# State tails kept by row and turned 96 to 128 columns at a time, and the last output formed from turned f and x with one scale per token

## The chip, the cores and the metric

The kernel runs on one core of one Trainium2 chip. Times are device microseconds of that core, from one profiled execution where a trace is read and as a median of runs where a time is compared. TensorE (PE) multiplies and transposes, its weight loads are shown apart (PEld), VectorE (DVE) and ScalarE (ACT) work elementwise, GpSimd (POOL) does small copies and issues DMAs, SyncE (SP) issues the large ones.

## What is computed

One inference step of a two-layer decoder trunk: 256 prompt tokens and 8 decoding samples, 264 tokens in all, model width 2048. Layer 0 is a recurrent block (causal convolution of width 4 and RG-LRU), layer 1 is latent attention over pages; behind each comes a gated MLP whose gate branch has a causal convolution of width 3.

```python
def conv_ffn(xn, buf0, w_g, w_u, cw, cb, w_d):
    gc, new_buf = causal_dwconv(xn @ w_g, buf0, cw, cb)
    h = jax.nn.gelu(gc, approximate=True) * (xn @ w_u)
    return h @ w_d, new_buf
...
    f, fb = conv_ffn(rms_norm(x, g[2]), ffn_buf0[l], ...)
    new_ffn_buf.append(fb)
    x = x + rms_norm(f, g[3])
```

Besides x (y_p for the prompt, y_s for the samples) the step returns states: the last gate columns of each MLP (p_ffc, s_ffc), the last inputs of the recurrent convolution (p_rgc, s_rgc), the last hidden state (p_h, s_h), and the new latent and key rows (p_kv, s_kv, p_kr, s_kr).

## The kernel before

Everything lies turned on the chip: a tile is 128 features by 264 tokens, x is 16 such tiles (x[:, k, :]). Weights stream from memory through eight raw slots in chunks of 512x256. ScalarE copies each chunk to a high half (hi, line 779), VectorE subtracts it to a low half (lo, line 1169), and TensorE forms three products per 128x128 block (lines 1825 to 1827). A group is a pair of output tiles of one or four chunks, accumulated in two of four banks acc; VectorE copies or scales it out (counted by the semaphore acc_read), and a group waits until the group two before it is out.

Outputs leave by rows, so tiles have to be transposed. The list `plan` holds units: `mid` has 26, of which 20 are four tiles of a tail with 9 to 11 columns each (4 of rg_tail, 4 of h_tail, 12 of ff_tail of layer 0) and 6 are latent and key rows; `end` has 24, twelve of ff_tail of layer 1 and twelve of x (per 512 features: two of 128 tokens, one of 8). For a unit, `turn_out` has TensorE transpose its tiles into a bank mis (line 2048), `rows_out` has ScalarE copy the bank to a row slot (line 1013), and `send` issues the DMAs (line 458), from GpSimd for mid and from SyncE for end. The tails themselves are small GpSimd copies of the last columns of gs or f, made while the layers run (lines 668, 689, 720).

The middle units lie between the twelve query groups (chunks C_UQ on, one chunk per group, 24 matmuls): two ahead of the first group, then two behind each. VectorE does there, group by group: lo of the chunk four ahead, the copy of the finished group, and one item of `latent_keys` (sums, key rotation, the reciprocal and scaling of the latent, its low half) or two rotations `rope`. Behind group 1 TensorE forms a sum over features (row_sum, line 1927) from VectorE's ssum, and behind groups 3, 6 and 9 two rotation products (line 2064). Then come eight groups on w_uk, whose chunks are also transposed (raw, line 2107); they start once all middle units are copied.

The end: the last projection of the MLP is eight groups of four chunks. `block_end` collects squares of f and the sum; TensorE spreads the sum over all features by a product with ones (lines 1903, 1905), ScalarE takes the root of 128x264 (line 813), VectorE the reciprocal rf of 128x264 (line 1211). `block_sum` scales f by rf (lines 1442, 1451) and adds it, times the norm's weight, to x (line 1447), tile by tile; then TensorE transposes x, four tiles at a time. Units of ff_tail fill TensorE and ScalarE meanwhile.

Of the kernel before, what the change touches and what calls it, by code (L numbers as in the profile page):

```python
# [29 lines left out]
ds = bass.ds  # L30
# [113 lines left out]
def build(nc, I, O):  # L144
    with ExitStack() as ctx:
# [34 lines left out]
        spare = sb("spare", [P, 4], F32)  # L180
        rg_at = at[0]
# [99 lines left out]
        yrows = sb("yrows", [P, 4, 512], F32, h_at)  # L281
# [4 lines left out]

        pT_ps, o_ps = (mis[2], acc[1]), (acc[3], mis[3])
# [102 lines left out]
        s.out_rows = sem("out_rows")  # L390
        s.shifted = sem("shifted")
# [10 lines left out]
        def out_plan_mid():  # L402

            for g in range(KT // 4):
                yield [rg_tail[:, 4 * g + k, :] for k in range(4)], 3 + NB, [
                    (O["p_rgc"][0, 0, :, 512 * g:512 * g + 512], 0, 3),
                    (O["s_rgc"][0, :, 2, 512 * g:512 * g + 512], 3, NB)]
            for g in range(KT // 4):
                yield [h_tail[:, 4 * g + k, :] for k in range(4)], 1 + NB, [
                    (O["p_h"][0, :, 512 * g:512 * g + 512], 0, 1),  # L410
                    (O["s_h"][0, :, 512 * g:512 * g + 512], 1, NB)]
            yield from out_plan_ff(0)

        def out_plan_ff(l):
            for g in range(FT // 4):
                yield [ff_tail[:, 4 * g + k, :] for k in range(4)], 2 + NB, [
                    (O["p_ffc"][l, 0, :, 512 * g:512 * g + 512], 0, 2),
                    (O["s_ffc"][l, :, 1, 512 * g:512 * g + 512], 2, NB)]

        def out_plan_c():  # L420
            for t in range(2):
                yield [cT[:, k, t * P:(t + 1) * P] for k in range(LT)], P, [
                    (O["p_kv"][0, t * P:(t + 1) * P, :], 0, P)]
            yield [cT[:, k, S:T] for k in range(LT)], NB, [(O["s_kv"][:, 0, :], 0, NB)]
            for t in range(2):
# [3 lines left out]
        def out_plan_y():
            for g in range(KT // 4):  # L430
                for t in range(2):
                    yield [x[:, 4 * g + k, t * P:(t + 1) * P] for k in range(4)], P, [
                        (O["y_p"][0, t * P:(t + 1) * P, 512 * g:512 * g + 512], 0, P)]
                yield [x[:, 4 * g + k, S:T] for k in range(4)], NB, [
                    (O["y_s"][:, 0, 512 * g:512 * g + 512], 0, NB)]

        mid = list(out_plan_mid()) + list(out_plan_c())
        end = list(out_plan_ff(1)) + list(out_plan_y())
        plan = mid + end

        def sent(n):

            first = 0 if n < len(mid) else len(mid)
            sems = s.end_sent if first else s.mid_sent
            k = (n - first) % 4
            return sems[k], sum(16 * len(plan[m][2]) for m in range(first + k, n + 1, 4))

        def row_slot(n):
            return rows[:, n % 4, :] if n < len(mid) else yrows[:, (n - len(mid)) % 4, :]

        def row_width(tiles):
            return sum(t.shape[0] for t in tiles)

        def send(engine, n):

            engine.wait_ge(s.out_rows, n + 1)
            for dst, r, m in plan[n][2]:
                engine.dma_start(dst, row_slot(n)[r:r + m, 0:row_width(plan[n][0])]).then_inc(sent(n)[0], 16)

        def row_bank(n):  # L460

            return mis[n % 2] if n < len(mid) else mis[(n - len(mid)) % 3]
# [47 lines left out]
        def _(sp):  # L510
# [113 lines left out]
            for n in range(len(plan) - 4, len(plan)):  # L624
                sp.wait_ge(*sent(n))

        MID_STALL = 2

        def mid_with(e):
            rest = len(mid) - MID_STALL
            return range(MID_STALL + rest * e // 12, MID_STALL + rest * (e + 1) // 12)


        @block.gpsimd
        def _(pool):
# [74 lines left out]
            def ffn(l, cs0, cw0):  # L712
                with pool.Fori(0, SECTIONS) as sec:
                    with pool.Fori(0, 8) as i:
# [5 lines left out]
                        pool.tensor_copy(ff_tail[:, ds(sec * 16 + i * 2, 2), :], gs[:, :, S - 2:T])\  # L720
# [22 lines left out]
            ffn(1, CS_FFN1, 32)  # L743
            squares(3, G_END - KT // 2)
# [25 lines left out]
        def _(act):  # L770
# [45 lines left out]
            def ramp(n, base, xt, sq_to, c0):  # L816
# [13 lines left out]
                split(c0 + 7)  # L830

# [175 lines left out]
            def rows_out(n):  # L1007
                act.wait_ge(s.out_turned, n + 1)
                if 4 <= n < len(mid) or n >= len(mid) + 4:
                    act.wait_ge(*sent(n - 4))  # L1010
                tiles, m, _ = plan[n]
                w = row_width(tiles)
                act.activation(row_slot(n)[0:m, 0:w], row_bank(n)[0:m, 0:w], ACT.Copy).then_inc(s.out_rows, 1)

            for n in range(MID_STALL):
                rows_out(n)
# [1354 lines left out]
```

## Time and profile before

| | us |
|---|---|
| median of three runs | 2520.66 (2520.55 to 2521.44) |
| the profiled execution | 2521.58 |
| its span, first to last instruction | 2519.9 |
| TensorE busy, share of the span | 2450.5, 97% |
| VectorE | 1586.3, 63% |
| ScalarE | 1104.8, 44% |
| GpSimd | 202.4, 8% |
| mean granted TensorE clock | 0.991 of full |

The span leaves out 1.68 us of the profiled execution. Busy TensorE time is modelled ends of pipelined matmuls, so it says where TensorE works without gaps, not how fast; the distance from start to start of its instructions says what one of them costs.

### The profile page before, as it was taken

How to read it: one execution, taken by the hardware profiler on the slowest of the kernel's cores; microseconds unless marked ns; L12 is line 12 of the kernel's file. 1: busy time of each engine (PE TensorE's matmuls, PEld its weight loads, DVE VectorE, ACT ScalarE, POOL GpSimd, SP SyncE). 2: the span in 40 equal slices, each digit the busy share in tenths (PEclk: the TensorE clock that was granted, in tenths of full speed). 3: DMA queues.
4: the chain of work that ended last, by engine and by line, in shares of the span. 5: the costliest groups of instructions: out<-in, count | busy, mean ns of one | idle time of the engine just before them, and what ended most of it. 6: DMA issues, size and time to landing. Idle time of an engine off the chain costs nothing.

```text
span 2519.9 us, 53929 instructions
## 1 busy us (share of the span) xinstructions
PE 2450.5 (97%) x20287; PEld 2381.8 (95%) x20287; DVE 1586.3 (63%) x2707; ACT 1104.8 (44%) x1567; POOL 202.4 (8%) x331
## 2 busy tenths in 40 slices
PE   6999999999999999999899999999999999999998
PEld 5999999999999999999897768999999999999997
DVE  4888568664566546664885546487654666456654
ACT  4378444343344334443653334354443444334434
POOL 1010120000000000002032300200000000000011
PEclk9999999999999999999999989999999999999999
DMA  6554655655565555555455512546555556555552
GB/s 223 167 176 142 192 159 160 190 178 181 175 188 178 184 180 178 176 187 179 122 158 185 190 51 88 180 138 190 178 187 179 180 170 191 181 175 183 183 184 72
DMA packets 428658, 425.80 MB, mean 169 GB/s; under 512 B 29116, under 2 KB 416276, under 8 KB 428264
## 3 DMA queue, kind: packets, MB, share of 16 engines
q1 hardware_dynamic: 422872, 413.53, 51.9%
q0 software_dynamic: 5248, 8.16, 1.1%
q10 hardware_dynamic: 432, 2.66, 0.3%
q8 instruction: 70, 1.15, 0.2%
q14 instruction: 36, 0.29, 0.0%
HBM read 420.86 MB, written 3.95 MB: 169 GB/s over the span
## 4 chain that ended last, share of the span: by engine, by line
PE 88%; DVE 7%; ACT 3%; issue 1%; SPq 0%; DMA 0%; DVEq 0%; POOL 0%; ACTq 0%
PE acc L1825 27%; PE acc L1826 26%; PE acc L1827 26%; DVE lo L1169 2%; PE acc L2149 1%; DVE x L1447 1%; PE mis L2245 1%; PE mis L2167 1%; PE mis L2244 1%; PE mis L2196 1%; SPq L558 0%; DVE f L1442 0%; ACT hi L779 0%; PE mis L2048 0%; DVE lo_ahead L1180 0%
## 5 line engine op out<-in xcount | busy, mean ns | idle before, releaser
L1169 DVE TENSOR_TENSOR lo<-raw,hi 128x1024 fp32r<-128x1024 f32 x724 | 874.2, 1224 | 741.0 <-ACT hi L779 740.2
L779 ACT ACTIVATE hi<-raw 128x1024 fp32r<-128x1024 f32 x724 | 755.2, 1056 | 783.6 <-PE acc L1827 776.9
L1825 PE MATMUL acc<-xnh,hi 128*128 128x264 f32 x3568 | 1018.2, 285 | 16.5 <-DVE lo L1169 9.8
L1826 PE MATMUL acc<-xnl,hi 128*128 128x264 f32 x3568 | 1013.5, 284 | 0.0
L1827 PE MATMUL acc<-xnh,lo 128*128 128x264 f32 x3568 | 1013.1, 284 | 0.0
L1825 PEld LDWEIGHTS acc<-xnh,hi 128*128 128x128 f32 x3568 | 673.3, 189 | 18.0 <-issue 13.3
L1826 PEld LDWEIGHTS acc<-xnl,hi 128*128 128x128 f32 x3568 | 673.9, 189 | 0.5
L1827 PEld LDWEIGHTS acc<-xnh,lo 128*128 128x128 f32 x3568 | 671.9, 188 | 0.0
L1825 PE MATMUL acc<-hh,hi 128*128 128x264 f32 x2048 | 582.0, 284 | 0.0
L1827 PE MATMUL acc<-hh,lo 128*128 128x264 f32 x2048 | 581.0, 284 | 0.0
L1826 PE MATMUL acc<-hl,hi 128*128 128x264 f32 x2048 | 580.9, 284 | 0.0
L1826 PEld LDWEIGHTS acc<-hl,hi 128*128 128x128 f32 x2048 | 386.2, 189 | 0.0
L1825 PEld LDWEIGHTS acc<-hh,hi 128*128 128x128 f32 x2048 | 385.9, 188 | 0.0
L1827 PEld LDWEIGHTS acc<-hh,lo 128*128 128x128 f32 x2048 | 384.9, 188 | 0.0
L959 ACT ACTIVATE ge<-cv 128x264 f32<-128x264 f32 x96 | 35.5, 417 | 230.7 <-DVE cv L1260 230.7
L720 POOL COPY ff_tail<-gs 128x20 f32 x48 | 17.2, 359 | 1341.2 <-DVE gs L1502 1341.2
L802 ACT ACTIVATE hh<-us 128x264 f32 (+1 forms) x96 | 37.5, 425 | 112.5 <-DVE us L1517 112.5
L1257 DVE SCALAR_TENSOR_TENSOR cv<-gs,cwf,cv 128x255 f32<-128x255 f32 x192 | 83.6, 476 | 0.2 <-DVE cv L1260 0.2
L710 POOL TENSOR_TENSOR sq_sum<-sq_sum,sq_pair 128x528 f32<-128x528 f32 x24 | 51.1, 2129 | 1.9
L1233 DVE TENSOR_TENSOR hl<-us,hh 128x264 f32 (+1 forms) x96 | 38.7, 433 | 16.8 <-ACT hh L802 16.2
L708 POOL TENSOR_TENSOR sq_pair<-f 128x528 f32<-128x528 f32 x24 | 27.6, 1150 | 208.1 <-DVE f L1554 104.0
L740 POOL DMA_DIRECT2D kpage<-in_cache_k_rope x64 | 34.3, 535 | 72.0 <-PE mis L2198 60.0
(344 smaller groups left out, 2074.0 us busy)
## 6 DMA issues: line engine op xcount, KB each, us to landing
raw<-in_w_ffn_g SPq DMA_DIRECT2D x192, 512.0 KB, 4.4
raw<-in_w_ffn_u SPq DMA_DIRECT2D x192, 512.0 KB, 4.2
raw<-in_w_ffn_d SPq DMA_DIRECT2D x192, 512.0 KB, 3.5
raw<-in_w_rg_in SPq DMA_DIRECT2D x64, 512.0 KB, 5.2
raw<-in_w_rg_o SPq DMA_DIRECT2D x32, 512.0 KB, 3.5
raw<-in_w_mla_o SPq DMA_DIRECT2D x32, 512.0 KB, 3.4
cpage_h<-in_cache_kv_latent SPq DMA_DIRECT2D x48, 256.0 KB, 4.7
raw<-in_w_dq SPq DMA_DIRECT2D x8, 512.0 KB, 3.5
```

The lines of the kernel that those rows point to most:

```text
L708: pool.tensor_tensor(sq_pair[:, :, :], tiles, tiles, ALU.mult).then_inc(s.sq_step, 1)
L710: pool.tensor_tensor(sq_sum[:, :, :], sq_sum[:, :, :], sq_pair[:, :, :], ALU.add)\
L740: pool.dma_start(kpage[:, b % 3, g, :], kcache[ds(page, 1), :, :].rearrange("a k c -> k (a c)"))\
L779: act.activation(high_at(c, e)[:, :, 0:n], raw[:, c % RAW, :, 0:n], ACT.Copy).then_inc(s.hi_ready, 1)
L802: act.activation(hh[:, ds(tile + m, 1), :], src[:, m:m + 1, :], ACT.Copy).then_inc(s.h_hi, 1)
L959: act.activation(ge[:, m, :], cv[:, m, :], ACT.Gelu_apprx_tanh).then_inc(s.gelu_done, 1)
L1169: dve.tensor_tensor(low_at(c, e)[:, :, 0:n], raw[:, c % RAW, :, 0:n], high_at(c, e)[:, :, 0:n].bitcast(F32), ALU.subtract).then_inc(s.lo_r ...
L1233: dve.tensor_tensor(hl[:, ds(tile + m, 1), :], src[:, m:m + 1, :], hh[:, ds(tile + m, 1), :].bitcast(F32), ALU.subtract).then_inc(s.h_read ...
L1257: ins = dve.scalar_tensor_tensor(out=dst(m, lag, S), in0=src[:, m, 0:S - lag], scalar=wk, in1=dst(m, lag, S), op0=ALU.mult, op1=ALU.add)
L1825: pe.matmul(out, wh, xh, start=start, stop=False)
L1826: pe.matmul(out, wh, xl, start=False, stop=False)
L1827: return pe.matmul(out, wl, xh, start=False, stop=stop)
```

## The change

The tails are stored with the row index ahead of the tile index: rg_tail as 128 x 11 x 16, h_tail as 128 x 9 x 16, ff_tail as 128 x 10 x 48. One transpose then takes all 16 tiles of eight rows (128 columns), or all 48 tiles of two rows (96 columns). mid shrinks to six units, standing behind query groups 0, 1, 7, 8, 9 and 10, none ahead of the first; end shrinks to two units with ff_tail, which stand between the sixth and the seventh of the eight groups of the last projection.

The last `x = x + rms_norm(f, g)` is no longer done on turned tiles. ScalarE multiplies each tile of f by the norm's weight in place. TensorE transposes four tiles of x and four of f for each of eight pieces of 128 tokens by 512 features; ScalarE copies the x piece out (x_rows), VectorE forms f times one scale per token plus x in one instruction and writes the output row. The sum over features is made per token by products with one column of ones, so root and reciprocal are 128x2 and 8x1. The eight samples go as one 128x128 piece: sample and tile as columns (x_last, f_last), the scale spread by a product with `spread`.

```diff
-        rg_tail = sb("rg_tail", [P, KT, 3 + NB], F32)
-        h_tail = sb("h_tail", [P, KT, 1 + NB], F32)
+        rg_tail = sb("rg_tail", [P, 3 + NB, KT], F32)
+        h_tail = sb("h_tail", [P, 1 + NB, KT], F32)
-        ff_tail = sb("ff_tail", [P, FT, 2 + NB], F32)
+        ff_tail = sb("ff_tail", [P, 2 + NB, FT], F32)
...
+        YX_BANKS, YF_BANKS = (mis[0], mis[2]), (mis[1], acc[0], acc[1])
...
+        mid = [
+            ([piece(tail_rows(rg_tail, slice(3, 3 + NB)), P, 0, apart(O["s_rgc"][0, :, 2, :])),
+              piece(tail_rows(h_tail, slice(1, 1 + NB)), P, P, joined(O["s_h"][0, :, :])),
+              ff_samples(0, 0, 2 * P), ff_samples(0, 2, 3 * P)], [(P, 0, 2 * P), (2 * FT, 2 * P, 2 * P)]),
+            ([ff_samples(0, 4, 0), ff_samples(0, 6, P), ff_prompt(0, 2 * P),
+              piece(tail_rows(rg_tail, slice(0, 3)), 3 * KT, 3 * P, joined(O["p_rgc"][0, 0, :, :]))],
+             [(2 * FT, 0, 3 * P), (3 * KT, 3 * P, P)]),
+            latent_unit(slice(0, P), O["p_kv"][0, 0:P, :]),
+            latent_unit(slice(P, S), O["p_kv"][0, P:S, :]),
+            latent_unit(slice(S, T), O["s_kv"][:, 0, :]),
...
+        end = [([ff_samples(1, b, P * b // 2) for b in range(0, NB, 2)], [(2 * FT, 0, 512)]),
+               ([ff_prompt(1, 0)], [(2 * FT, 0, P)])]
...
+        ROWS_AT = {0: 0, 1: 1, 7: 2, 8: 3, 9: 4, 10: 5}
...
             def conv_tail(i):
                 pool.wait_ge(s.acc_read, i * 2 + 2)
-                pool.tensor_copy(rg_tail[:, ds(i * 2, 2), :], gs[:, :, S - 3:T]).then_inc(s.tail_saved, 1)
+                pool.tensor_copy(rg_tail[:, :, ds(i * 2, 2)].rearrange("p r k -> p k r"), gs[:, :, S - 3:T]).then_inc(s.tail_saved, 1)
...
+            def scaled(j):
+                act.activation(f[:, j, :], f[:, j, :], ACT.Copy,
+                               scale=PT[:, PT_NORM + 7 * KT + j:PT_NORM + 7 * KT + j + 1]).then_inc(s.f_scaled, 1)
...
             ffn(1, C_FFN1, H_FFN1)
-            block_end(3, N_F1, 2 * G_END, None)
-            root(N_F1, D)
             for n in range(len(mid), len(plan)):
                 rows_out(n)
+            for j in range(KT - 2):
+                act.wait_ge(s.sq_step, 3 * SQ_STEPS + max(1, j - j % 2))
+                scaled(j)
+            block_end(3, N_F1, 2 * G_END, None)
...
+            x_out(0)
+            act.wait_ge(s.stat_ready, N_F1 + 1)
+            act.activation(rms_t[:, 0:2], mis[3][:, 0:2], ACT.Sqrt, scale=1.0 / D, bias=eps[:, 0:1])
...
+            x_out(1)
+            for j in range(KT - 2, KT):
+                scaled(j)
+            act.wait_ge(s.f_scaled, KT)
+            act.activation(f_last[:, :, :], f[:, :, S:T].rearrange("p k b -> p b k"), ACT.Copy).then_inc(s.f_scaled, 1)
+            for n in range(2, 8):
+                x_out(n)
...
-            block_sum(3, PT_NORM + 7 * KT, lambda j: None)
+            dve.wait_ge(s.rms_ready, N_F1 + 1)
+            dve.reciprocal(rf_t[:, 0:2], rms_t[:, 0:2])
...
+            for n in range(8):
+                dve.wait_ge(s.y_turned, n + 1)
+                dve.wait_ge(s.x_copied, n + 1)
+                dve.scalar_tensor_tensor(out=yrows[:, n, :], in0=YF_BANKS[n % 3][:, :],
+                                         scalar=rf_t[:, n % 2:n % 2 + 1], in1=x_rows[:, n, :], op0=ALU.mult, op1=ALU.add).then_inc(s.y_step, 1)
...
+            ffn(C_FFN1, G_FFN1, H_FFN1, XN_3, N_X3, between=turn_tail)
...
+            def turn_x_rows(n):
...
+                if n >= 2:
+                    pe.wait_ge(s.x_copied, n - 1)
...
+            def turn_f_rows(n):
...
+                if n >= 3:
+                    pe.wait_ge(s.y_step, n - 2)
...
+            turn_x_rows(0)
+            turn_f_rows(0)
+            turn_x_rows(1)
+            pe.wait_ge(s.sum_ready, N_F1 + 1)
+            pe.wait_ge(s.sq_done, N_F1 + 1)
+            for c, tokens in enumerate((slice(0, P), slice(P, S))):
+                pe.matmul(mis[3][:, c:c + 1], ssum[:, tokens], ones[:, 0:1], start=True, stop=False)
+                pe.matmul(mis[3][:, c:c + 1], sq_last[:, 1, tokens], ones[:, 0:1], start=False, stop=True)
```

On TensorE, behind query group 3 (kc is the constant with the identity, qr and cqh are operands of the queries), before:

```order
L1827 MATMUL acc1<-cqh_103,lo_52 128x264
L2064 MATMUL mis2<-qr_111,kc_54 128x264
L2064 MATMUL mis3<-qr_111,kc_54 128x264
L2048 MATMUL mis0<-kc_54,ff_tail_65 10x128 x4
L2048 MATMUL mis1<-kc_54,ff_tail_65 10x128 x4
L1825 MATMUL acc2<-cqh_103,hi_51 128x264
L1826 MATMUL acc2<-cql_104,hi_51 128x264
```

and in the changed kernel:

```order
L1892 MATMUL acc1<-cqh_105,hi_51 128x264
L1893 MATMUL acc1<-cql_106,hi_51 128x264
L1894 MATMUL acc1<-cqh_105,lo_52 128x264
L2126 MATMUL mis2<-qr_113,kc_54 128x264
L2126 MATMUL mis3<-qr_113,kc_54 128x264
L1892 MATMUL acc2<-cqh_105,hi_51 128x264
L1893 MATMUL acc2<-cql_106,hi_51 128x264
L1894 MATMUL acc2<-cqh_105,lo_52 128x264
```

The eight transposes are gone there; the rotation products and the next group follow each other directly.

On TensorE at the program's end, before (the first row is the last matmul of the projection):

```order
L1827 MATMUL acc1<-hh_68,lo_52 128x264
L2048 MATMUL mis0<-kc_54,ff_tail_65 10x128 x4
L2048 MATMUL mis1<-kc_54,ff_tail_65 10x128 x4
L1903 MATMUL mis3<-ssum_58,ones_55 128x264
L1905 MATMUL mis3<-sq_last_77,ones_55 128x264
L2048 MATMUL mis2<-kc_54,ff_tail_65 10x128 x4
L2048 MATMUL mis0<-kc_54,ff_tail_65 10x128 x4
```

and now:

```order
L1894 MATMUL acc1<-hh_70,lo_52 128x264
L2386 MATMUL mis0<-kc_54,x_49 128x128 x4
L2397 MATMUL mis1<-kc_54,f_72 128x128 x4
L2386 MATMUL mis2<-kc_54,x_49 128x128 x4
L2406 MATMUL mis3<-ones_55,ssum_58 128x1
L2407 MATMUL mis3<-ones_55,sq_last_79 128x1
L2406 MATMUL mis3<-ones_55,ssum_58 128x1
L2407 MATMUL mis3<-ones_55,sq_last_79 128x1
L2408 MATMUL mis3<-ones_55,ssum_58 8x1
L2409 MATMUL mis3<-ones_55,sq_last_79 8x1
L2397 MATMUL acc0<-kc_54,f_72 128x128 x4
```

Twelve transposes of x and f stand ahead of the sum, which is six products of one column; further transposes of x and f alternate behind it.

On VectorE at the same place, before:

```order
L1578 TENSOR_TENSOR f_70<-acc1,f_70 128x264
L1211 RECIPROCAL rf_57<-rms_59 128x264
L1451 TENSOR_TENSOR f_70<-f_70,rf_57 128x264
L1447 SCALAR_TENSOR_TENSOR x_49<-f_70,PT_53,x_49 128x264
L1451 TENSOR_TENSOR f_70<-f_70,rf_57 128x264
L1447 SCALAR_TENSOR_TENSOR x_49<-f_70,PT_53,x_49 128x264
L1442 TENSOR_TENSOR f_70<-f_70,rf_57 128x528
L1447 SCALAR_TENSOR_TENSOR x_49<-f_70,PT_53,x_49 128x264 x2
```

and now:

```order
L1631 TENSOR_TENSOR f_72<-acc1,f_72 128x264
L1872 RECIPROCAL rf_t_64<-rms_t_63 128x2
L1873 RECIPROCAL rf_t_64<-rms_t_63 8x1
L1878 SCALAR_TENSOR_TENSOR yrows_145<-mis1,rf_t_64,x_rows_150 128x512
L1878 SCALAR_TENSOR_TENSOR yrows_145<-acc0,rf_t_64,x_rows_150 128x512
L1878 SCALAR_TENSOR_TENSOR yrows_145<-acc1,rf_t_64,x_rows_150 128x512
```

The scalings of f and the updates of x (25 instructions in all) are replaced by eight output steps, one copy and one step for the samples.

## Rows read from the trace of the kernel before

**Rows 1.** The page, busy us (share of the span) and instructions of each engine.

```profile
PE 2450.5 (97%) x20287; PEld 2381.8 (95%) x20287; DVE 1586.3 (63%) x2707; ACT 1104.8 (44%) x1567; POOL 202.4 (8%) x331
```

**Rows 2.** Timeline, TensorE: start, us, engine, line, out<-in, shapes, count, [idle before].

```profile
1277.46 1.04 PE L2048 MATMUL mis<-kc,rg_tail 128*11 128x128 f32 x8
1278.25 0.37 PE L1825 MATMUL acc<-cqh,hi 128*128 128x264 f32 x1
...
1281.25 1.04 PE L2048 MATMUL mis<-kc,rg_tail 128*11 128x128 f32 x8
1282.04 0.37 PE L1825 MATMUL acc<-cqh,hi 128*128 128x264 f32 x1
...
1285.65 0.71 PE L1927 MATMUL mis<-ssum,ones 128*128 128x264 f32 x2 [0.43 <-DVE ssum L1206]
...
1318.34 1.05 PE L2064 MATMUL mis<-qr,kc 128*128 128x264 f32 x4
1319.23 1.04 PE L2048 MATMUL mis<-kc,cT 128*128 128x128 f32 x8
1320.02 0.37 PE L1825 MATMUL acc<-cqh,hi 128*128 128x264 f32 x1
...
1328.35 1.09 PE L2107 MATMUL mis<-kc,raw 128*128 128x128 f32 x8 [1.15 <-ACT rows L1013]
```

**Rows 3.** Timeline of VectorE between the query groups.

```profile
1276.87 1.26 DVE L1617 TENSOR_TENSOR cql<-preq,cqh 128x1056 fp32r<-128x1056 f32 x1
...
1282.60 1.23 DVE L1169 TENSOR_TENSOR lo<-raw,hi 128x1024 fp32r<-128x1024 f32 x1 [0.39 <-ACT hi L779]
...
1292.48 0.76 DVE L1599 COPY qr<-acc 128x264 f32<-128x264 f32 x2
...
1296.62 1.22 DVE L1169 TENSOR_TENSOR lo<-raw,hi 128x1024 fp32r<-128x1024 f32 x1
1297.75 0.76 DVE L1599 COPY qn<-acc 128x264 f32<-128x264 f32 x2
...
1300.99 1.22 DVE L1169 TENSOR_TENSOR lo<-raw,hi 128x1024 fp32r<-128x1024 f32 x1
```

**Rows 4.** Timeline, SyncE: the first page loads.

```profile
1333.65 3.99 SPq L602 DMA_DIRECT2D cpage_h<-in_cache_kv_latent  x8
```

**Rows 5.** Timeline of the end, all engines.

```profile
2486.40 1.06 ACT L779 ACTIVATE hi<-raw 128x1024 fp32r<-128x1024 f32 x1 [1.86 <-PE acc L1827]
...
2497.75 1.03 PE L2048 MATMUL mis<-kc,ff_tail 128*10 128x128 f32 x8
2498.41 0.42 ACT L844 ACTIVATE sq_last<-f 128x264 f32<-128x264 f32 x1 [3.86 <-DVE f L1578]
...
2500.23 1.80 DVE L1211 RECIPROCAL rf<-rms 128x264 f32<-128x264 f32 x1 [1.85 <-ACT rms L813]
...
2514.81 1.53 PE L2048 MATMUL mis<-kc,x 128*128 128x128 f32 x12 [1.58 <-DVE x L1447]
2515.50 1.60 ACT L1013 ACTIVATE yrows<-mis 128x512 f32<-128x512 f32 x3 [1.19 <-PE mis L2048]
...
2517.13 0.30 SPq L458 DMA_DIRECT2D out_y_s<-yrows  x1
```

**Rows 6.** Groups by line: count | busy us, mean ns of one | idle before.

```profile
L1687 DVE COPY ctp<-acc 128x512 f32<-128x512 f32 x31 | 21.1, 689 | 7.7 <-PE acc L2149 7.6
...
L1447 DVE SCALAR_TENSOR_TENSOR x<-f,PT,x 128x264 f32<-128x264 f32 x16 | 7.3, 491 | 0.3
...
L858 ACT ACTIVATE xnh<-x,PT 128x264 fp32r<-128x264 f32 x16 | 7.5, 510 | 10.1 <-DVE x L1447 10.1
```

**Rows 7.** Timeline, TensorE: a matmul of two columns, and what follows.

```profile
1448.37 0.28 PE L2183 MATMUL mis<-psum,same 128*128 128x2 f32 x2
1448.51 0.41 PE L2186 MATMUL mis<-kc,prob_s 128*128 128x128 f32 x2
```

**Rows 8.** TensorE by windows: stretch, length, busy (x), granted clock, DMA share, GB/s.

```profile
1488.00:1492.00 4.00, 4.00 (x13) 0.50 0.00 0
```

More of the change, by code:

```diff
@@ L429, in out_plan_y, with apart @@
[L429 to L438, printed above, removed]
+        def apart(ap):
+            return [ap[b, :].rearrange("(k p) -> k p", p=P) for b in range(ap.shape[0])]
@@ new lines, in joined, with piece, tail_rows, ff_samples @@
+        def joined(ap):
+            return [ap.rearrange("b (k p) -> (b k) p", p=P)]
+        def piece(tile, m, col, dst, w=P):
+            return tile, m, col, w, dst
+        def tail_rows(tail, rows):
+            return tail[:, rows, :].rearrange("p r k -> p (r k)")
+        def ff_samples(l, b, col):
+            return piece(tail_rows(ff_tail, slice(2 + b, 4 + b)), 2 * FT, col, apart(O["s_ffc"][l, b:b + 2, 1, :]))
+        def ff_prompt(l, col):
+            return piece(tail_rows(ff_tail, slice(0, 2)), 2 * FT, col, joined(O["p_ffc"][l, 0, :, :]))
@@ L445, in sent @@
             k = (n - first) % 4
-            return sems[k], sum(16 * len(plan[m][2]) for m in range(first + k, n + 1, 4))
+            return sems[k], sum(16 * len(p[4]) for m in range(first + k, n + 1, 4) for p in plan[m][0])
         def row_slot(n):
-            return rows[:, n % 4, :] if n < len(mid) else yrows[:, (n - len(mid)) % 4, :]
-        def row_width(tiles):
-            return sum(t.shape[0] for t in tiles)
+            return rows[:, n % 4, :] if n < len(mid) else end_rows[:, n - len(mid), :]
         def send(engine, n):
             engine.wait_ge(s.out_rows, n + 1)
-            for dst, r, m in plan[n][2]:
-                engine.dma_start(dst, row_slot(n)[r:r + m, 0:row_width(plan[n][0])]).then_inc(sent(n)[0], 16)
+            for _, m, col, w, dst in plan[n][0]:
+                step = m // len(dst)
+                for b, to in enumerate(dst):
+                    engine.dma_start(to, row_slot(n)[step * b:step * b + step, col:col + w]).then_inc(sent(n)[0], 16)
         def row_bank(n):
-            return mis[n % 2] if n < len(mid) else mis[(n - len(mid)) % 3]
+            return mis[n % 2]
         row_plan = []
@@ L2053, in _ @@
             pe.wait_ge(s.ht_saved, 8)
-            for n in range(MID_STALL):
-                turn_out(n)
             def rotate(j):
@@ new lines, in turn_f_rows @@
+            def turn_f_rows(n):
+                g, t = divmod(n, 2)
+                pe.wait_ge(s.f_scaled, 4 * (g + 1))
+                if n == 1:
+                    pe.wait_ge(s.acc_read, 2 * (G_END - 1))
+                if n >= 3:
+                    pe.wait_ge(s.y_step, n - 2)
+                for k in range(4):
+                    last = pe.transpose(YF_BANKS[n % 3][:, P * k:P * k + P], f[:, 4 * g + k, t * P:(t + 1) * P], ident)
+                last.then_inc(s.y_turned, 1)
+            turn_x_rows(0)
@@ new lines, in _ @@
+            turn_f_rows(0)
[5 more added lines that the diff above has]
+                pe.matmul(mis[3][:, c:c + 1], sq_last[:, 1, tokens], ones[:, 0:1], start=False, stop=True)
+            pe.matmul(mis[3][0:NB, 2:3], ssum[:, S:T], ones[:, 0:1], start=True, stop=False)
@@ new lines, in _ @@
+            pe.matmul(mis[3][0:NB, 2:3], sq_last[:, 1, S:T], ones[:, 0:1], start=False, stop=True)\
+                .then_inc(s.stat_ready, 1)
+            turn_f_rows(1)
+            for n in range(2, 8):
+                turn_x_rows(n)
+                turn_f_rows(n)
+            pe.wait_ge(s.acc_read, 2 * G_END)
+            pe.wait_ge(s.spread_set, 2)
+            pe.transpose(acc[2][:, 0:P], x_last[:, :, :].rearrange("p b k -> p (b k)"), ident).then_inc(s.x_turned, 1)
+            pe.wait_ge(s.rstd_ready, N_F1 + 1)
@@ L2323 @@
+            pe.matmul(mis[3][:, 4:5], spread[:, :, :].rearrange("p b k -> p (b k)"), rf_t[0:NB, 2:3], start=True, stop=True)
+            pe.wait_ge(s.f_scaled, KT + 1)
+            pe.transpose(acc[3][:, 0:P], f_last[:, :, :].rearrange("p b k -> p (b k)"), ident).then_inc(s.y_turned, 1)
 _INS = ["x_prompt", "x_sample", "state_rglru_h", "state_rglru_conv", "state_ffn_conv", "cache_kv_latent",
```

144 lines of the change are left out of this document (82 added, 62 removed).

## Prediction

> **What bounds the kernel now.** The page comes first: TensorE is busy 97% of the span [rows 1], and the chain of work that ended last is TensorE's matmul lines nearly everywhere. So an instruction saved on TensorE is worth its spacing only where TensorE is what ends last, and the change touches two places: 1277 to 1330 us, and everything after 2474 us. I read both in the timeline, engine by engine.
>
> In the first place TensorE runs twelve query groups of 24 matmuls with eight transposes of tails behind each. A group with its transposes starts at 1278.25, its transposes at 1281.25 and the next group at 1282.04 [rows 2]: 3.00 us for a group, 0.79 for eight transposes, 0.099 each. (0.09 of the 3.00 is the restart: the first matmul shows 0.37, a running one 0.28; a group that follows without a gap takes 2.91.) VectorE is nearly as full: it makes the low halves (lo), copies each group out, and has a reciprocal, latent scalings and rotations between [rows 3]. A group may start only when the group two before it has been copied out.
>
> In the second place VectorE is the bound: the last matmul slot ends at 2497.75, the reciprocal of 128x264 runs at 2500.23, then scalings of f and updates of x until the last twelve transposes can start at 2514.81; behind these come three ScalarE copies and the last DMA at 2517.13, 2.77 us before the end at 2519.90 [rows 5].
>
> **Part 1: the tails in the middle.** The 26 units (95 transposes) become 6 units (24 transposes). Priced by count that is 71 x 0.099 = 7.0 us. I walk it instead, because not all of it lies on the path.
>
> The first two units stood ahead of group 0. They are hidden: they start at 1277.46, but cql, which group 0 needs, ends at 1276.87 + 1.26 = 1278.13 [rows 2, 3]. Group 0 stays at 1278.25. Group 1 comes 0.4 earlier, at 1281.65, but behind it stands the row sum, which waited for VectorE's ssum until 1285.65 [rows 2]; that chain starts at the end of group 0 (the lo at 1282.60 is 1.35 us behind it, [rows 3]), so it does not move. Four transposes in place of eight then put group 2 at 1286.60 (before 1286.99).
>
> From here there are no transposes until group 7, and VectorE takes over. Group 2 ends at 1289.55, lo at 1290.95, copy at 1292.09, and from there the fixed distances of [rows 3] hold: copy to next lo 1292.48 to 1296.62 = 4.14, lo to copy 1.13, copy 0.77, copy to next lo with two rotations 1297.75 to 1300.99 = 3.24. Group 3's copy is then done at 1292.09 + 4.14 + 1.13 + 0.77 = 1298.13. Group 4 starts at 1293.8 (after two rotations of 0.89 in all) and ends at 1296.8, so TensorE waits 1.4 us and group 5 starts at 1298.2. Next lo at 1300.60, group 4's copy done at 1302.50: group 6 starts at 1302.6, after another wait of 1.3 us. From there TensorE leads again: 3.0 per group, 0.89 for rotations behind groups 6 and 9, 0.4 for four transposes behind groups 7, 8 and 9, 0.3 behind 10. Group 7 starts at 1306.5, 8 at 1309.9, 9 at 1313.3, 10 at 1317.6, 11 at 1320.9, its end is 1323.9. ScalarE's copy of the last unit lies one group back now, so the wait of the transposes of raw for it [rows 2] is gone too: they start at 1323.9 instead of 1328.35. **Gain 4.45 us.** What is queued behind them (copy of group 10 done 1323.9, of group 11 at 1327.1, needed at 1327.6) fits.
>
> The new copies on ScalarE (two or three per unit, 0.2 to 0.6 us) stand where ScalarE idles. GpSimd issues 35 DMAs instead of 46, and SyncE waits for the last of them ahead of the first page loads at 1333.65 [rows 4]; the last unit is sent one group earlier than before, so these keep up with the shift. The tail copies on GpSimd now write with a stride; the waits name nobody behind them, one follows only each gate-and-up pair of eight chunks (over 20 us by 2.91 a chunk), so their cost stays hidden. Bounds for part 1: 7.0 if VectorE's distances shrink, 2 if one more group waits as groups 5 and 6 do.
>
> **Part 2: the last tails.** Five transposes stand between groups of the last projection, where TensorE is the bound: 5 x 0.1 plus 0.1 for the restart is 0.55 us lost. ScalarE's copies and nine DMA issues there fall into ScalarE's and SyncE's idle time. From the end of its last hi at 2487.46 to the last square at 2498.41 ScalarE has 10.9 us [rows 5]; the two copies (0.7) and fourteen scalings, 0.51 each and 0.42 apart [rows 6], take 6.6; 4.3 are left for the square of 0.42, the table load and the small root that stand there already.
>
> A width rule bears on this. The rows: eight transposes of ten-column tails and eight of 128-column cT have the same 0.79 us. The Trainium skill ("TensorE: Matmul & The Clock Gate", LDWEIGHTS) states that a weight load takes its column count over 1.2 in ns, 107 against 8 ns here, which speaks against widening; if loads added to the pace, the five would cost 0.5 us more. The trace does not bear it out for loads that run beside the transpose before, and the sum leaves it out.
>
> **Part 3: the last output.** I count from t = 0, the end of the last matmul slot. TensorE does twelve 128x128 transposes first; twelve take 1.53 with the last one's 0.27 [rows 5], so 0.114 apart: 1.37. The last square ends at 1.08 (2498.83), so it is covered and 0.3 late. Six matmuls of one column replace two of 264: the nearest row has two such instructions in 0.14 [rows 7], so twelve take 0.85; the far bound is the 0.22 of a 264-column one, 2.6. I take 0.85 because the width fits. Square root on two small pieces: ScalarE takes 0.42 for 264 columns and some 0.6 for 512 (three in 1.60 overlap, [rows 5]), so about 0.2 is left for one or two columns, an estimate; done at 2.85. The small reciprocals replace one of 1.80 and get the same 0.2 together with their handover: the first output step starts at 3.2, where before the reciprocal ended at 2500.23 + 1.80, that is at 4.3.
>
> Then eight output steps on VectorE. Not in the trace: a two-input operation of 128x512 with one input in PSUM. Below: the 128x512 PSUM copy, 0.69 [rows 6]. Above: twice the 0.49 of the 264-column one, 0.98. I take 0.75, nearest the copy. Per step TensorE has 8 x 0.114 = 0.92, ScalarE 0.50 for a copy (three in 1.60, [rows 5]), VectorE 0.7: TensorE paces. One wait remains: ScalarE does the scalings of f 14 and 15 and the small f_last before its third copy, which ends at 5.05; the transposes of x for step 4 wait for it from 4.5 to 5.1. From there four times x and f at 0.46 each end at 8.77, seen at 8.97; the eighth step ends at 9.75, the small copy and the sample step at 10.25, DMA issue at 10.3, and 2.77 as before: the end is at **t + 13.05**. Before it was 2519.90 - 2497.75 = 22.15. **Gain 9.1 us.** Bounds: 10.0 (nothing waits, steps of 0.69) and 6.0 (statistics at 2.6, steps of 0.98 that now pace, half a microsecond at each second handover).
>
> **Sum.** 2519.90 - 4.45 + 0.55 - 9.10 = 2506.90 us span. The profiled execution took 2521.58, 1.68 above its span: 2508.6. The median of the three runs shown is 0.92 below the profiled one, so against it the forecast is **2507.6 us**, 13 us or 0.5% faster. Everything else shifts whole.
>
> **Rivals.** (a) The middle gives nothing or little: VectorE's two waits grow to a third, or TensorE's clock falls after them. For: windows in which TensorE waited are followed by a granted clock of 0.50, that is 1.2 GHz [rows 8]; the place now gets two waits within 6 us. Against: the new waits fill under a third of the 10 us they lie in, and TensorE is busy on both sides. The skill page named above (The HAM clock gate) says the same: the clock follows recent activity. Price from the rows: four microseconds at half clock lose 2; with a second such stretch all of 4.45 is gone: 2512. (b) The removed transposes count in full: 2505. (c) The end chain is paced by ScalarE and VectorE handovers, not TensorE: 1.3 us per step instead of 0.92 gives 3 us more, 2510.6. (d) Slower than before: GpSimd's output queue. Thirteen DMAs in one unit, and latent rows cut in four pieces; if the pieces of 512 bytes drain so slowly that the last lands late, SyncE's page loads wait. Between 1333.65 and the first use of pages lie eight groups on w_uk with eight transposes each, 3.79 us apiece from 1328.35, to 1358.7 at least: 20 us are covered with the loading itself, and the run is slower once the last landing comes over 20 + 13 = 33 us late. For: already these loads start 5.3 us behind the last unit's copy at 1328.35 [rows 2, 4], so SyncE waits for the queue. Against: the queue issues eleven DMAs fewer, and moves the same bytes. At 45 us late it gives 2507.6 + 45 - 20 = 2533. (e) Not doing what it says: if the end stays bound by one full-width normalisation, only the middle counts, 2516; but the instructions are gone from VectorE's order.
>
> **How the numbers follow.** Forecast (2506 to 2509.5) 0.55; (a) 0.15; (b) or a faster end, 2503.5 to 2506, 0.10; (c) 0.13, up to 2512; (e) or a sum of (a) and (c), near 2515.6 to 2519, 0.04; (d) 0.03. Range for 8 in 10: 2504 to 2512. A measurement here tells apart about 0.2%, 5.0 us; faster means under 2515.6, so 0.93 faster, 0.04 same, 0.03 slower.
>
> **What would show it.** Transposes of raw near 1323.9 with two TensorE waits of over 1 us ahead of groups 5 and 6 (part 1); group 0 unmoved at 1278.25; the last matmul slot 3.9 us earlier than 2497.75; 13 us from there to the end, the first output step 3.2 us in, steps about 0.92 apart with one gap at the fifth. It is wrong if the clock falls between 1296 and 1310, if the output steps are over 1.1 apart, or if the page loads start later than 1333.65.

## The result and the profile after

| | before | after |
|---|---|---|
| median | 2520.66 us (2519.48 to 2522.27, 9 runs) | 2511.90 us (2511.07 to 2517.28, 9 runs) |
| ratio after to before | | 0.9966, 95% interval 0.9956 to 0.9976 |
| the profiled execution | 2521.58 us | 2511.58 us |
| its span | 2519.9 us | 2509.9 us |
| mean granted TensorE clock in it | 0.991 | 0.995 |

The change saves 8.8 us by the medians, two thirds of the 13.1 that were forecast (2507.6). 2511.9 lies at the upper end of the forecast range, 2512.0. The spans differ by 10.0 us.

The busy time of the page, changed kernel (answers to [rows 1]):

```profile
PE 2441.2 (97%) x20201; PEld 2378.9 (95%) x20201; DVE 1579.0 (63%) x2693; ACT 1095.5 (44%) x1556; POOL 199.1 (8%) x322
```

The middle, timeline of TensorE in the changed kernel (answers to [rows 2]; columns as there):

```profile
1283.36 0.36 PE L1892 MATMUL acc<-cqh,hi 128*128 128x264 f32 x1 [0.77 <-DVE cql L1670]
...
1290.79 0.71 PE L1996 MATMUL mis<-ssum,ones 128*128 128x264 f32 x2 [0.85 <-DVE ssum L1259]
...
1297.99 1.16 PE L2126 MATMUL mis<-qr,kc 128*128 128x264 f32 x4 [0.24 <-DVE qr L1652]
...
1303.26 0.39 PE L1892 MATMUL acc<-cqh,hi 128*128 128x264 f32 x1 [1.20 <-DVE qn L1652]
...
1307.63 0.39 PE L1892 MATMUL acc<-cqh,hi 128*128 128x264 f32 x1 [1.17 <-DVE qn L1652]
...
1329.35 1.04 PE L2169 MATMUL mis<-kc,raw 128*128 128x128 f32 x8
```

From group 0 to the transposes of raw it is 1329.35 - 1283.36 = 45.99 us, against 1328.35 - 1278.25 = 50.10 before: 4.11 saved, 4.45 forecast. The two waits ahead of groups 5 and 6 are there, 1.20 and 1.17 us, and the wait for the last copy of rows is gone. But group 0 starts 5.1 us later than in [rows 2], and nothing of the change stands ahead of it.

The end, timeline of all engines in the changed kernel (answers to [rows 5]):

```profile
2496.80 0.60 PE L2386 MATMUL mis<-kc,x 128*128 128x128 f32 x4
2497.24 0.60 PE L2397 MATMUL mis<-kc,f 128*128 128x128 f32 x4
2498.11 0.28 PE L2406 MATMUL mis<-ones,ssum 128*128 128x1 f32 x2
2498.99 0.19 PE L2408 MATMUL mis<-ones,ssum 128*8 128x1 f32 x2
2499.17 0.66 PE L2397 MATMUL acc<-kc,f 128*128 128x128 f32 x4
2499.28 0.26 ACT L1202 ACTIVATE rms_t<-mis,eps 128x2 f32<-128x2 f32 x1 [0.89 <-PE mis L2409]
2499.95 0.75 DVE L1878 SCALAR_TENSOR_TENSOR yrows<-mis,rf_t,x_rows 128x512 f32<-128x512 f32 x1
2501.98 0.66 PE L2386 MATMUL mis<-kc,x 128*128 128x128 f32 x4 [0.40 <-ACT x_rows L1198]
2502.91 0.60 PE L2386 MATMUL mis<-kc,x 128*128 128x128 f32 x4
2503.78 0.60 PE L2386 MATMUL mis<-kc,x 128*128 128x128 f32 x4
2507.22 0.37 SPq L650 DMA_DIRECT2D out_y_s<-yrows  x1
```

The last matmul slot ends at 2496.80 and the span at 2509.90: 13.1 us, forecast 13.05, before 22.15. The first output step starts 3.15 in (forecast 3.2) and takes 0.75 (taken: 0.75); the single gap, at the fifth piece of x, ends 5.18 in (forecast 5.1); from there a step takes 0.87 (2503.78 - 2502.91; forecast 0.92).

So both places do what was forecast, and still the last matmul slot is only 0.95 us earlier than before, not 3.9. Laid out by the same instructions of both profiles:

| stretch | forecast | measured |
|---|---|---|
| start to the chunk split at 72.49 (after: 74.23) | 0 | +1.7 |
| from there to group 0 | 0 | +3.4 |
| group 0 to the transposes of raw | -4.45 | -4.1 |
| from there to the last matmul slot (1169.40, after 1167.45) | +0.55 | -1.95 |
| last slot to the end | -9.1 | -9.05 |
| sum | -13.0 | -10.0 |

What is wrong stands in the rows of two stretches in which nothing but the streaming three-pass matmuls runs. TensorE by windows, before (columns: stretch, length, busy and number of instructions, granted clock, DMA share, GB/s):

```profile
500.00:1100.00 600.00, 600.00 (x4957) 1.00 0.57 180
1700.00:2400.00 700.00, 700.00 (x5782) 1.00 0.57 182
```

and in the changed kernel:

```profile
500.00:1100.00 600.00, 600.00 (x4940) 1.00 0.57 180
1700.00:2400.00 700.00, 700.00 (x5762) 1.00 0.57 180
```

The clock is full in both, TensorE has no gap in either, and yet 20 fewer instructions start in 700 us. From start to start of a matmul it is 121.11 ns before and 121.53 after: 0.42 ns, 0.35%. The kernel has 3 x 5984 = 17,952 of them (24 for each weight chunk), so this is worth 7.5 us at most; some run in stages where TensorE waits anyway. The other sign comes from the stretch at 1455 to 1570 us. Before:

```profile
1455.00:1500.00 45.00, 39.16 (x305) 0.81 0.18 59
1500.00:1545.00 45.00, 45.00 (x273) 1.00 0.19 60
1545.00:1570.00 25.00, 22.08 (x145) 0.86 0.33 104
```

after:

```profile
1455.00:1500.00 45.00, 39.02 (x343) 0.92 0.19 60
1500.00:1545.00 45.00, 44.82 (x270) 1.00 0.19 60
1545.00:1570.00 25.00, 22.26 (x166) 0.93 0.41 131
```

TensorE runs less of it at half clock, and from the transposes of raw to the output projection's first matmul it takes 220.9 us instead of 226.2, 5.3 less.

### The profile page after: what moved, and what is told of

Read it like the earlier page. It is cut to its first block, busy times and chain, and to the rows that moved or that the text cites. A ratio compares the mean times of both kernels' runs of the same rounds, so it can differ in the third digit from the quotient of the medians.

```text
span 2509.9 us, 53676 instructions
## 1 busy us (share of the span) xinstructions
PE 2441.2 (97%) x20201; PEld 2378.9 (95%) x20201; DVE 1579.0 (63%) x2693; ACT 1095.5 (44%) x1556; POOL 199.1 (8%) x322
## 4 chain that ended last, share of the span: by engine, by line
PE 88%; DVE 7%; ACT 3%; issue 1%; SPq 1%; DMA 0%; POOL 0%; DVEq 0%; ACTq 0%
PE acc L1892 27%; PE acc L1893 27%; PE acc L1894 26%; DVE lo L1222 2%; PE acc L2211 1%; PE mis L2229 1%; PE mis L2307 1%; PE mis L2258 1%; ACT hi L809 1%; PE mis L2306 1%; DVE x L1500 1%; SPq L578 1%; DVE lo_ahead L1233 0%; PE mis L2260 0%; DVE f L1495 0%
```

## The experiments

Two theories for the slower pace. **A**: the two new tiles rms_t and rf_t, 32 bytes each, stand in SBUF ahead of rg_tail and so move every tile behind them, the activations xnh, xnl, hh and hl among them, by 64 bytes; the address sets the pace. **B**: the pace goes with the changed instructions, or with the run.

**e1: the kernel before with 64 unused bytes.**

```diff
         spare = sb("spare", [P, 4], F32)
+        hole = sb("hole", [P, 16], F32)
         rg_at = at[0]
```

> The kernel before, with an unused tile of 64 bytes between spare and rg_tail: every tile behind it (rg_tail to f and the free region, xnh, xnl, hh and hl among them) lies 64 bytes further, as in the changed kernel, and nothing else differs. Theory A (the address of the streamed activations sets the matmuls' pace): the spacing of the three-pass matmuls goes from 121.1 to 121.5 ns as in the changed kernel, over some 17,000 of them +7 us, so about 2527.5 us, 3 either way for one half-clock stretch more or less. Rival B (the pace went with the changed instructions, or with the run): spacing 121.1, time 2520.7.

Measured 2528.36 us (2524.52 to 2530.49, 11 runs; before, on the same chip, 2520.88), ratio 1.0024 (1.0015 to 1.0032). The windows of e1 have the changed kernel's numbers, in a kernel with no changed instruction:

```profile
500.00:1100.00 600.00, 600.00 (x4939) 1.00 0.58 180
1700.00:2400.00 700.00, 700.00 (x5762) 1.00 0.58 181
```

The same chunk split of the last projection, before:

```profile
2477.67 1.06 ACT L779 ACTIVATE hi<-raw 128x1024 fp32r<-128x1024 f32 x1 [1.90 <-PE acc L1827]
```

and in e1:

```profile
2484.42 1.06 ACT L780 ACTIVATE hi<-raw 128x1024 fp32r<-128x1024 f32 x1 [1.92 <-PE acc L1828]
```

6.75 us later, 0.38 of which is there by 72 us, so 6.4 us come between. By position among the 24 matmuls of a chunk, e1 has the changed kernel's spacings too, each within 0.1 ns. A holds, B falls.

**e2: the changed kernel without moved tiles.**

```diff
         spare = sb("spare", [P, 4], F32)
-        rms_t = sb("rms_t", [P, 4], F32)
-        rf_t = sb("rf_t", [P, 4], F32)
+        rt = sb("rt", [P, 8], F32, at[0] - 32)
+        rms_t, rf_t = rt[:, 0:4], rt[:, 4:8]
```

> The changed kernel with rms_t and rf_t in the 32-byte slot of spare, which is done with by then, so that nothing behind spare is moved. Theory A: spacing back at 121.1 ns, 7 us less than the changed kernel, about 2505. Rival B: spacing 121.5, time 2512.

Measured 2506.45 us (2503.87 to 2512.02, 5 runs), ratio 0.9941 (0.9928 to 0.9954); the pace is back:

```profile
1700.00:2400.00 700.00, 700.00 (x5782) 1.00 0.58 181
```

This is near the time forecast for the change, 2507.6, but the five executions lie between 2503.9 at a clock of 0.995 and 2512.0 at 0.989, and the median is the one at 0.993. So it shows that the pace is back, and not that the forecast time was met. The spread of 8 us goes with the clock (below).

**e3: the new end alone**, without moved tiles; the middle's list, its loops and its order are those of before, reading the tails with a stride.

> The new end alone, with the output units of the middle as before (tails read with a stride, 22 units), and rms_t and rf_t in spare's slot. My prediction's Part 3 alone: last matmul slot to the end 13.1 instead of 22.2 us, the middle from group 0 to the raw transposes 50.1 as before, so 2520.7 - 9.1 + 0.1 = 2511.7 by theory A (spacing 121.1); by B, if the new end's code goes with the slower pace, 2518.5. If the missing half-clock stretches of the changed kernel also come from elsewhere than the middle, up to 5 less.

Measured 2513.49 us (2511.10 to 2513.90, 5 runs), ratio 0.9964 (0.9951 to 0.9977). The end is 13.1 us from the last slot, the middle 50.11, the pace 121.11. By the same chunk splits, 0.75 us are lost by 72 us and 0.57 between 2409 and 2478 us, where the last tails were put (forecast 0.55): 2520.9 - 9.05 + 0.57 + 0.75 = 2513.2. The expectation, 2511.7, had left out most of the last two. The clock is that of before, 0.992 in four of five.

**e4: the new middle alone**, no new tile, the end as before.

> The new middle alone, with the end and the last tails as before, and no new tile. Part 1 alone: group 0 to the raw transposes 46.0 instead of 50.1, last matmul slot to the end 22.2, so 2520.7 - 4.1 = 2516.6 by theory A (spacing 121.1), 2523.5 by B if the middle's code goes with the slower pace. If it is the shift of the middle that takes away two of the four half-clock stretches between 1459 and 1558 us, 5 us less: 2511.5.

Measured 2521.65 us (2512.29 to 2524.40, 12 runs), ratio 0.9993 (0.9982 to 1.0003): no gain by the median. In its profile group 0 starts at 1282.78 and the raw transposes at 1328.77, 45.99 us:

```profile
1282.78 0.36 PE L1882 MATMUL acc<-cqh,hi 128*128 128x264 f32 x1 [0.77 <-DVE cql L1674]
...
1328.77 0.27 PE L2159 MATMUL mis<-kc,raw 128*128 128x128 f32 x1
```

The 4.1 us are there, and lost again elsewhere. Counted by the same chunk splits as in the kernel before, e4 is 1.6 us late at 72 us, 2.8 at 271 and 4.4 at 1260, and 0.4 behind the middle. Two of these steps lie where its granted clock falls:

```profile
240.00:270.00 30.00, 27.72 (x207) 0.89 0.57 181
1200.00:1260.00 60.00, 53.59 (x405) 0.94 0.41 116
```

The kernel before has 1.00 and 0.97 there, the changed kernel 1.00 in both. The twelve executions of this one program lie on levels, each with its own mean granted clock: 2524.4 at 0.988, 2522.3 at 0.989, 2521.6 at 0.990, 2517.0 at 0.993, 2512.6 at 0.994. That is about 2 us for each 0.001. All executions of the kernel before whose clock is on record lie at 0.991 or 0.992, eight of nine of the changed kernel at 0.995 (median 2511.7) and one at 0.992 (2517.3), 5.6 us for 0.003.

**e5 and e6: which distance counts.** e5 is e2 with 64 bytes between raw and hi, so that weights and activations move together; e6 is e2 with 32 bytes ahead of rg_tail.

```diff
+        gap = sb("gap", [P, 16], F32)
         hi_at = at[0]
```

> As e2 (the changed kernel without moved tiles), with an unused 64-byte tile between raw and hi: the split weights hi and lo and everything behind them, the activations too, lie 64 bytes further, so their distance from each other stays as in e2 and their distance from raw and x grows. If the distance between weights and activations sets the matmuls' pace, the spacing stays 121.1 ns; if the activations' own address does, it is 121.5 as in e1.

> As e2, with an unused 32-byte tile ahead of rg_tail, so that the activations lie 32 bytes further instead of 64. If the pace goes with how far they are moved, the spacing lies between, 121.3 ns; if only a move across some boundary counts, it is 121.1 or 121.5.

One execution each: 2512.85 and 2510.03 us, at clocks of 0.989 and 0.995, so the pace is what to read. e5:

```profile
1700.00:2400.00 700.00, 700.00 (x5782) 1.00 0.58 181
```

e6:

```profile
1700.00:2400.00 700.00, 700.00 (x5762) 1.00 0.57 180
```

With both moved the pace is unchanged, 121.11 ns; moved against each other by 32 bytes it is 121.53. So what counts is where the tiles ahead of spare, the split weights among them, and those behind it, the activations among them, lie to each other, and not in proportion. That it is these two of them is argued: they are the operands of the matmuls that slow down, and no run moves the activations alone.

**e9 and e10: 96 and 128 bytes**, otherwise as e6.

> As e6, with 96 bytes instead of 32. At 0, 32 and 64 bytes the mean spacing was 121.11, 121.53 and 121.53 ns, with another of the three passes the slow or the fast one each time. If the pattern repeats every 128 bytes, 96 is the last unseen case: 121.5 if only 0 is good, below 121.1 if a better one exists (each 0.1 ns is 1.7 us of the whole).

> As e6, with 128 bytes. If the pattern repeats every 128 bytes, spacing 121.11 ns and the same three values by pass as in e2; if it repeats over more, 121.5 or another value.

e9:

```profile
1700.00:2400.00 700.00, 700.00 (x5795) 1.00 0.58 181
```

e10:

```profile
1700.00:2400.00 700.00, 700.00 (x5782) 1.00 0.58 181
```

The mean spacing, and by pass the spacing from its matmul to the next one, between 500 and 1100 us:

| moved by | mean, ns | weights hi, activations high | hi, low | lo, high |
|---|---|---|---|---|
| 0 (e2) | 121.11 | 121.46 | 120.68 | 121.20 |
| 32 (e6) | 121.53 | 120.83 | 121.98 | 121.77 |
| 64 (after) | 121.53 | 122.03 | 120.68 | 121.87 |
| 96 (e9) | 120.83 | 121.25 | 120.20 | 121.05 |
| 128 (e10) | 121.11 | 121.46 | 120.68 | 121.19 |

128 bytes give back the values of 0 within 0.01 ns, and 96 bytes are better than any: 0.28 ns under the kernel before, an estimated 5 us of the whole.

The column "moved by" is not the distance of one pair of operands. The tiles of the activations lie 264 x 4 = 1056 bytes apart, 32 more than a multiple of 128, so the tiles of every kernel stand at all four positions in turn. A move changes which block of a chunk meets which position. Why that changes the mean is open.

**e14: the kernel before with 96 unused bytes**, and nothing else.

> The kernel before with nothing changed but an unused tile of 96 bytes ahead of rg_tail. If the address is the whole of it, the pace is 120.83 ns and the time 2520.7 - 4.8 = 2515.9, at the mean clock of 0.992 that the kernel before shows in nearly every execution; if the clock is then another, 2 us for each 0.001. If the pace were bound to the changed code, 2520.7.

The pace is 120.83 ns, as in e9, so it goes with the address and not with the changed code. The time is 2521.88 us (2513.63 to 2525.59, 11 runs), ratio 0.9998 (0.9989 to 1.0006): no gain by the median, where 2515.9 was expected at a clock of 0.992. Nine executions lie at clocks of 0.988 to 0.990 (2521.1 to 2525.6), two at 0.993 (2513.6 and 2514.0). So the clock's level moves in a kernel with old middle and old end.

**e7: two units into the two waits.**

```diff
-        ROWS_AT = {0: 0, 1: 1, 7: 2, 8: 3, 9: 4, 10: 5}
+        ROWS_AT = {0: 0, 1: 1, 4: 2, 5: 3, 9: 4, 10: 5}
```

> As e2, with the third and fourth output units of the middle behind groups 4 and 5 instead of 7 and 8, where TensorE waits 1.20 us each for a bank. If that wait covers them, the stage from group 0 to the raw transposes takes 45.9 - 2 x 0.45 = 45.0 us; if ScalarE's copies (0.58 each) or the wait for cT put the groups behind off, 45.9 or more.

The waits shrink from 1.20 to 0.75 us, and from group 0 to the raw transposes it is 45.97 us against e2's 45.99: no gain. Group 8 starts 0.37 us earlier than in e2, counted from group 0, and group 9 only 0.02, since a new wait of 0.79 us for VectorE's copy (qn) stands ahead of it. So these eight transposes cost nothing where they were either; VectorE sets the pace there.

**e8 and e11: matmuls in the waits.** To keep TensorE at work where the clock fell, unused products were put ahead of its waits; they add nothing to the output.

```diff
+            def fill(bank, n):
+
+                for k in range(n):
+                    pe.matmul(bank[:, 0:T], cTh[:, k % LT, 0:P], cTh[:, k % LT, :], start=True, stop=True)
+
+            fill(acc[1], 16)
             turn_probs(NB - 1)
+            fill(acc[1], 12)
             value_pair(0)
...
+                if h in (0, 2):
+                    fill(mis[2], 20)
                 pe.wait_ge(s.prob, 2 * h + 2)
```

> As e2, with 84 further three-hundred-nanosecond-class matmuls whose results nobody reads, in the five waits of TensorE between 1455 and 1497 us (2.0, 1.5, 2.9, 2.1 and 2.7 us), so that it has no idle stretch over 0.5 us there. They compute nothing of the output. If the half-clock stretches of that stage follow those waits, they go, the granted clock is 0.995 or more in each execution, and the time is 2503 with a narrow spread (e2: 2503.9 to 2512.0). If they don't follow the waits, the spread stays, and 0 to 3 us are added where a fill runs over its wait.

> As e8, with shorter fills ahead of the four waits up to 1486 us (14, 9, 14 and 12 matmuls) and none in the fifth, since the fill there ran over: in e8 the transposes of head 2 came 167.15 us behind the raw transposes, 8.3 behind those of head 1, against 5.9 in the changed kernel. If that overrun is what e8 lost, the time from the raw transposes to the first matmul of the output projection is 221.0 us, as in the changed kernel (e8 224.5, e2 225.4), and the time is 2504 to 2505 in most executions. If the falls then come back at head 2, it is 2507.

e8, 2510.39 us (2507.23 to 2511.03, 5 runs, ratio 0.9950, 0.9936 to 0.9964), has no half clock between 1455 and 1500 us:

```profile
1455.00:1500.00 45.00, 44.64 (x398) 1.00 0.19 60
1500.00:1545.00 45.00, 45.00 (x273) 1.00 0.19 60
1545.00:1570.00 25.00, 22.08 (x154) 0.86 0.38 120
```

but the last fill runs over its wait (the transposes of head 2 follow it at once, 8.3 us behind those of head 1, against 5.9 in the changed kernel). The forecast of 2503 at a clock of 0.995 in every execution was missed: the five lie at 0.992 to 0.995. In e11 the stage takes 219.9 us, the shortest of all; its time is 2507.79 us (2503.81 to 2508.75, 5 runs, ratio 0.9947, 0.9933 to 0.9961), above the forecast 2504 to 2505 and no better than e2's by anything these runs can tell, and three of five executions lie at a clock of 0.992. The profiled one, at 0.993, has granted clocks under 1 at other places:

```profile
240.00:250.00 10.00, 8.22 (x47) 0.66 0.64 205
1210.00:1220.00 10.00, 7.43 (x46) 0.83 0.42 118
1240.00:1250.00 10.00, 10.00 (x73) 0.83 0.26 64
```

So in e8 the falls of that stage are gone with its waits: 1.00 between 1455 and 1500 us, where the thirteen profiles without fills show 0.77 to 0.92. The shorter fills leave some: 0.96 in e11, and 0.92 in e12 below, whose stage took 223.2 us. That filling pays is not shown.

**e13 and e12: the new kernel at the best distance, without and with fills.** e13 is e9 timed; e12 has e9's 96 bytes and e11's fills.

> The kernel of e9 again, timed: e2's median 2506.45 (2503.9 to 2512.0) less 4.8 for the pace, 2501.7; between 2499 and 2507.5 as the half-clock stretches fall (e9's one execution, at a mean clock of 0.990, 2509.5). A level of its own for each number of half-clock stretches, about 2 us for each 0.001 of the mean clock, would say that the clock, and not the code, makes the spread.

> The new end and middle with the 96-byte tile of e9 and the fills of e11. From the spacing in e9 (120.83 against 121.11 ns, over some 17,000 matmuls -4.8 us) and e11's median of 2507.8 (2503.8 to 2508.8): 2503, between 2499 and 2505. If the fills are worth nothing of their own, e13 is no slower than this.

e13: 2508.28 us (2501.58 to 2510.36, 6 runs), ratio 0.9939 (0.9928 to 0.9951), with levels again: 2501.6 at 0.993, 2507.5 to 2509.5 at 0.990, 2510.4 at 0.989. The median is 1.8 above e2's and was forecast at 2501.7; its clocks are lower. At 0.993 it is 4.8 below e2's one execution there (2506.4), the forecast gain of the pace. e12: **2504.18 us** (2502.39 to 2508.24, 5 runs), ratio 0.9931 (0.9918 to 0.9944), 7.7 us under the changed kernel and inside its forecast of 2499 to 2505; the lowest median of the versions tried. Its interval overlaps those of e2, e11 and e13, so neither the fills' worth nor its lead over them is shown.

e9 and e13 are one program, profiled twice. The same early chunk split, e9:

```profile
49.42 1.06 ACT L810 ACTIVATE hi<-raw 128x1024 fp32r<-128x1024 f32 x1 [0.91 <-PE acc L1895]
```

and e13:

```profile
50.33 1.06 ACT L810 ACTIVATE hi<-raw 128x1024 fp32r<-128x1024 f32 x1 [1.16 <-PE acc L1895]
```

So 0.9 us of start-up is chance between two executions, and the +1.7 of the changed kernel cannot be put down to the change by one profile. Nor was it undone: the twelve profiles of kernels with the new middle show 0.3 to 2.4 us by 72 us, those with the old one 0.4 (e1), 0.75 (e3) and 1.8 (e14). What causes it stays open.

## Why the prediction was right and wrong

**Part 1, the middle: right.** 4.1 us of 4.45, and e4 shows them alone. The two waits were forecast at 1.4 and 1.3 us and took 1.20 and 1.17. Walking VectorE's distances instead of counting transposes (7.0) was what gave it. e7 adds that VectorE goes on setting the pace behind group 6, where the prediction had "TensorE leads again".

**Part 2, the last tails: right.** 0.57 of 0.55 (e3). The sum as written, 5 x 0.1 plus 0.1, is 0.6.

**Part 3, the end: right as a sum, with two terms off.** 13.1 of 13.05. The twelve one-column instructions took 1.06 us instead of 0.85: eight with 128-column weights 0.11 each (2498.99 - 2498.11 = 0.88), four with eight-column weights 0.045 each (2499.17 - 2498.99 = 0.18). The moving operand has one column in both, so the cost goes with the width of the weights. The Trainium skill ("TensorE: Matmul & The Clock Gate", LDWEIGHTS) gives 107 ns for a load of 128 columns. The trace bears that out with 0.11 us; by the same rule eight columns are 7 ns, and the 0.045 on average here lie above it. The prediction had set the rule aside for transposes that run beside their loads. It took 0.07 from the pair of [rows 7], which stands, like the first pair here, directly behind transposes:

```profile
2498.11 0.28 PE L2406 MATMUL mis<-ones,ssum 128*128 128x1 f32 x2
2498.26 0.36 PE L2407 MATMUL mis<-ones,sq_last 128*128 128x1 f32 x2
2498.48 0.36 PE L2406 MATMUL mis<-ones,ssum 128*128 128x1 f32 x2
```

The first pair takes 0.15 until the next starts (there 0.14), but the next takes 0.22: a pair further on would have given 0.11 each. The later steps at 0.87 instead of 0.92 gave it back: four transposes and their neighbours are 0.109 apart there, not 0.114. Square root, reciprocal and step were as estimated.

**"Everything else shifts whole": this step failed.** The prediction took all stretches that the change does not touch at the times of before: a term of nothing, without a reason. The last matmul slot came 0.95 us earlier and not 3.9, and group 0, forecast unmoved at 1278.25, came 5.1 us later. Three things moved in these stretches:

- the place in SBUF of the activations against the weights: e1 and e2 show it from both sides, +6.4 us for the hole by the same chunk split from 72 to 2478 us, and 121.53 against 121.11 ns. The diff showed it, as two lines of allocation ahead of tiles that get their place by order; the prediction read these lines for their contents only, and had no term for it.
- the clock: the changed kernel ran at 0.995 where the kernel before runs at 0.992, worth some 6 us at 2 us for 0.001; in the two profiles it is the 5.3 us of the stage behind the raw transposes. That is not a gain of its instructions that the runs could tie down: the same instructions without moved tiles (e2) ran at 0.989 to 0.995, and e14 moved the level with one unused tile. What sets the level of an execution stays open.
- the start, +1.7 us, partly chance (above).

Together: -13.0, + 0.3 for the middle, + 6.4 for the pace, - 5.3 for the clock and + 1.7 for the start is -9.9, against the -10.0 of the spans. Two errors of opposite sign lay in one unexamined sentence, and that the time came as near as 4.3 us to the forecast is luck: the one execution of the changed kernel at the clock of before, 0.992, took 2517.28 us, 9.7 above it. Rival (a) gives a time near the measured one, 2512, for another reason: its mechanism, a third wait or a fall of the clock behind the two waits, did not happen, and the middle gave its gain; the granted clock is 1.00 from 1280 to 1330 us. Rivals (b), (c), (d) and (e) fell as well: the middle gave 4.1 and not 7.0; the output steps are 0.87 apart and not 1.3; the end took 13.1 us, so no full-width normalisation bounds it; and the page loads start at 1333.89, 4.5 us behind the raw transposes (before: 5.3). That is later than the 1333.65 named as a sign of being wrong, but by 0.24 us, with everything ahead of the middle 5.1 us late.

## What to carry to other kernels

Ahead of costing a change, list what it does to the addresses of tiles that it does not name; a new tile of 32 bytes belongs behind the large ones, or in a slot that is free by then. When matmuls stream at full clock without gaps, compare the number that start in the same window before and after: one line tells whether the pace is still the same, and a thousandth counts. The place of the operands is also something to try: 96 bytes gave the best pace here. And where an execution's mean clock takes levels, compare kernels at the same level or over many executions; a median of few can hide or invent 5 us here.

## What the runs showed of the hardware

- The mean pace of this kernel's stream of fp32r matmuls of 264 columns with 128-column weights changes when the tiles that hold the activations are moved against those that hold the weights: 121.11, 121.53, 121.53, 120.83, 121.11 ns at 0, 32, 64, 96 and 128 bytes, so 128 bytes bring it back. Moving both by 64 bytes changes nothing (e5). The Trainium skill ("TensorE: Matmul & The Clock Gate", Step-by-step: what each phase is for) has weights and moving operand on two independent read ports, and says: "Loading the next tile's weights doesn't steal SBUF read bandwidth from the running matmul." These runs speak against a complete independence: 0.6% of the pace, best to worst, hangs on where the two lie to each other. Which accesses meet is not shown.
- One program's executions spread by 0.5% with the clock: no code differs between 2512.3 and 2524.4 us in e4, and the mean granted clocks are 0.994 and 0.988.
- The falls to half clock between 1455 and 1500 us are gone in the one profile with all five waits there filled (e8: 1.00, against 0.85 in e2 and 0.81 before).
- A two-input operation of 128x512 on VectorE with one input in PSUM took 0.75 us; a square root of 128x2 0.26, a reciprocal of 128x2 0.17.
